# Expert weight loads issued only once the transfer two places back has landed

## The chip, the cores and the metric

The kernel runs on one core of one Trainium2 chip. The metric is the device time of one execution in microseconds (us), lower is better. The core has five engines with an instruction queue each: TensorE (PE in the profile, its weight loads PEld), VectorE (DVE), ScalarE (ACT), GpSimd (POOL) and SyncE (SP). SP computes nothing here: it issues transfers, which sixteen DMA engines carry out. An instruction waits for others through semaphores, and a transfer adds 16 to its semaphore once it has landed.

## The reference

An encoder layer over 1536 tokens of width 1024 (one sequence of 512, one of 1024), all in float32. RMS norm and one input projection feed two token mixers (bidirectional retention with 8 heads, and latent attention with 4 heads), whose outputs go through one output projection and are added to the input. Then a mixture of experts, and a last RMS norm. Cut to what matters here:

```
gate   = softmax over 4 groups, top 1;  softmax over its 8 experts, top 2
expert e: y = (silu(x @ w_g[e]) * (x @ w_u[e])) @ w_d[e]      # 32 experts, w_g, w_u: 1024 x 512, w_d: 512 x 1024
x      = x + sum over the token's two experts of gate * y
```

Each of the three matrices of an expert is 2 MB, so the 32 experts bring 201 MB from HBM.

## The kernel before, in words

Two phases stand ahead of the experts: the projections and mixers (to about 710 us of the span), and `phase_mix`, which applies the output projection, normalises the rows, routes the tokens and writes lists of tokens by expert. `phase_mix` also issues the first loads of expert weights: all three matrices of expert 0, and of expert 1.

`phase_experts` then takes blocks n = 0, 1, 2, ... of up to 128 tokens of one expert each. With these inputs there are 32 blocks, one for each expert. The blocks go in pairs: r = n // 2, half = n % 2. The loop over r is a loop on the chip with a register as its counter, with its first and last pairs written out. Every product is made in three passes (`three_passes`, L96 to L98): each operand is split into a high and a low part, and high x high, high x low and low x high are added. So each weight matrix m (0 gate, 1 up, 2 down) goes through these steps:

- SP issues its load from HBM into `raw[half][m]` (`load`, L1793). It first waits for `used(m)`: `s_gate`, `s_up` or `s_y` of block n - 2, that is, for TensorE to have finished with the matrix two blocks back, whose low part lay in the same memory. SP takes them in the order gate n, up n, down n - 1. A number of an expert is read from memory into a register with `expert(n)` (L2263) once for each call of the outer `load`.
- ScalarE waits for the landing (`s_raw[half][m]`) and for TensorE to be done with the matrix of block n - 1, then rounds the matrix into `w_hi[m]` (`upper`, L1799). There is one `w_hi` for each m.
- VectorE subtracts, for the low part `w_lo[half][m]` (`lower`, L1804), in place for even blocks.
- TensorE multiplies: gate n and up n (`take_in`), transposes of the next block's rows (L2414), down of block n - 1 (`give_out`) with the transposes of the hidden rows of block n between its parts (L2444).

Between these lie the smaller steps of a block: copies of the transposed rows (L2495, L2565), the gate function (L2532), the product of the hidden rows (`hidden`, L2579), and the scaled outputs (`take_y`, L2502 and L2572). GpSimd gathers the rows of each block from `h_rows` (L2309) and adds the results to `x_mid` in HBM (L2318), both by indirect DMA, on another DMA queue (q0 in the profile) than SP's (q1).

Nothing before the change limits how many weight transfers are under way, apart from the memory they go to. After the last loads SP waits for the results, brings the rows of `x_mid` back (L2285) and stores the outputs (L2290).

`settle_waits` adds 1 to a semaphore for which nobody waits.

Of the kernel before, what the change touches and what calls it, by code (L numbers as in the profile page):

```python
# [87 lines left out]
def settle_waits(eng, tick):  # L88


    eng.sem_inc(tick, 1)
# [2099 lines left out]
def phase_experts(nc, block, sems, split, plain, acc, ex, w_exp, h_rows, table, s_tick, x_mid, g_final, out, s_normed, count_blocks,  # L2191
# [4 lines left out]
    with ExitStack() as ctx:  # L2196
# [16 lines left out]
        s_raw, s_whi, s_wlo = ex.s_raw, ex.s_whi, ex.s_wlo  # L2213
# [21 lines left out]
        def last_pair(eng):  # L2235
            return eng.value_load(n_pairs[0:1, 1:2], min_val=0, max_val=(MORE + 1) // 2) + (NE // 2 - 1)
# [14 lines left out]
        @block.sync  # L2251
        def _(sp):
            sp.wait_ge(s_normed, TILES)
            sp.dma_start(g_row[:], g_final.partition_broadcast(P)).then_inc(s_const, 16)

            def load(n, half, pieces):
                e = expert(n)
                for m in pieces:
                    sp.wait_ge(ex.used(m), n - 1)
                    ex.load(sp, w_exp, e, m, half)  # L2260

            def expert(n):
                return n if isinstance(n, int) else sp.value_load(blocks[0:1, 0, bass.ds(n, 1)], min_val=0,  # L2263
                                                                  max_val=NE - 1)

            def step(r, half):
                n = 2 * r + half
                load(n, half, (0, 1))
                load(n - 1, 1 - half, (2,))

            load(2, 0, (0, 1))
            step(1, 1)
            sp.wait_ge(ex.s_pairs, 1)
            last = last_pair(sp)
            with sp.Fori(2, last) as r:
                for half in range(2):
                    step(r, half)
            for half in range(2):
                step(last, half)
            load(2 * last + 1, 1, (2,))  # L2280
            for half in range(2):
                sp.wait_ge(s_store[half], 16 * last)

            def fetch(j):
                sp.dma_start(x_place[j // 2][:, span(j)].rearrange("p (t n) -> p t n", t=2),  # L2285
                             x_mid[2 * j:2 * j + 2].rearrange("t p n -> p t n")).then_inc(s_xmid[j], 16)

            def keep(i):
                sp.wait_ge(s_out, i + 1)
                sp.dma_start(out[order[i]], x_sum[order[i]]).then_inc(s_kept, 16)  # L2290

            for j in (2, 3, 0, 1):
                fetch(j)
            sp.wait_ge(s_gate, 2 * last + 2)
            for j in (4, 5):
                fetch(j)
            for i in range(TILES):
                keep(i)
            sp.wait_ge(s_kept, 16 * TILES)
            sp.wait_ge(s_late_out, 32)  # L2300
# [452 lines left out]
```

## Time and profile before

| | us |
|---|---|
| median of 3 runs | 1536.94 |
| lowest and highest run | 1536.84, 1539.42 |
| the profiled execution's own time | 1536.46 |
| its span in the profile | 1535.0 |
| PE busy | 1404.0 (91%) |
| DVE busy | 1085.5 (71%) |
| ACT busy | 859.4 (56%) |
| POOL busy | 407.6 (27%) |
| DMA queue q1 (SP's), share of the 16 engines' span | 47.7% |
| DMA queue q0 (GpSimd's), share | 10.6% |

A busy share is of the whole span. The stages have different limits, so the rows below are taken from stretches of it. A row such as `acc<-shared,split` names what is written and from what; "L98" is line 98 of the kernel. In the DMA rows a time to landing runs from the issue on SP to the moment at which all parts have arrived.

### The profile page before, as it was taken

To read this page: it belongs to the slowest core of one execution; us is meant where nothing else is said; L and a number is where in the kernel's file an instruction comes from. 1 tells how busy PE (TensorE), PEld (TensorE's weight loads), DVE (VectorE), ACT (ScalarE), POOL (GpSimd) and SP (SyncE) were. 2 spreads that over 40 slices of the span, in tenths; PEclk is the share of its full clock that TensorE was granted. 3 is DMA by queue.
4 is the path that set the end of the run, shared out by engine and by line. 5 is a ranking of instruction groups with operands and counts; after the bars stand their busy time and mean duration, and the time that the engine had idled before them with its cause. 6 is when DMAs were issued, how large, how long until landed. Compare 5 with 4: busy or idle time off the path is not lost.

```text
span 1535.0 us, 23095 instructions
## 1 busy us (share of the span) xinstructions
PE 1404.0 (91%) x8472; PEld 1159.4 (76%) x8472; DVE 1085.5 (71%) x1526; ACT 859.4 (56%) x1029; POOL 407.6 (27%) x280
## 2 busy tenths in 40 slices
PE   5999899999978899986999959999999999999982
PEld 4788788888866777875888747888888777777771
DVE  4766765544456667663566768989998888888876
ACT  5644444433355555542444447777777777777764
POOL 2000111111132000000122243556654443444321
PEclk9999999999999999997999969999999999999996
DMA  8344412112311100013565558999999999999977
GB/s 272 118 152 145 161 66 103 68 65 83 103 42 49 58 25 28 15 49 116 171 247 211 197 196 305 390 392 393 387 392 385 378 367 375 370 379 381 380 270 292
DMA packets 63242, 329.12 MB, mean 214 GB/s; under 512 B 11862, under 2 KB 18406, under 8 KB 50882
## 3 DMA queue, kind: packets, MB, share of 16 engines
q1 hardware_dynamic: 45906, 278.60, 47.7%
q0 software_dynamic: 17264, 49.56, 10.6%
q8 instruction: 45, 0.74, 0.2%
q14 instruction: 27, 0.22, 0.0%
HBM read 285.06 MB, written 51.80 MB: 219 GB/s over the span
## 4 chain that ended last, share of the span: by engine, by line
PE 30%; DMA 13%; issue 4%; DVE 4%; ACT 2%; POOLq 0%; DVEq 0%; POOL 0%; SPq 0%; ACTq 0%
PE acc L96 9%; PE acc L98 9%; PE acc L97 9%; DMA plain<-in_w_gate 4%; DMA plain<-in_w_down 4%; DMA odd_gate<-in_w_gate 3%; ACT shared L1799 1%; PE acc L2414 1%; DVE even_lo L1804 1%; PE acc L2444 1%; PE acc L1994 1%; DVE plain L2617 1%; DMA s_x_mid<-plain 1%; DMA s_h_rows<-plain 1%; PE acc L2005 1%
## 5 line engine op out<-in xcount | busy, mean ns | idle before, releaser
L96 PE MATMUL acc<-shared,split 128*128 128x512 f32 x952 | 382.2, 401 | 16.8 <-DVE split L2062 11.4
L98 PE MATMUL acc<-shared,split 128*128 128x512 f32 x952 | 373.7, 393 | 0.0
L96 PEld LDWEIGHTS acc<-shared,split 128*128 128x128 f32 x952 | 180.9, 190 | 53.9 <-DVE split L2062 11.6
L1804 DVE TENSOR_TENSOR even_lo<-plain,shared 128x4096 fp32r<-128x4096 f32 x48 | 211.6, 4420 | 7.1 <-ACT shared L1799 6.3
L98 PEld LDWEIGHTS acc<-shared,split 128*128 128x128 f32 x952 | 180.3, 189 | 38.7
L96 PE MATMUL pa<-shared,a_xT_hi 128*128 128x512 f32 (+1 forms) x480 | 193.6, 403 | 16.2 <-DVE a_w_lo L736 14.0
L1799 ACT CAST shared<-plain 128x4096 fp32r<-128x4096 f32 x48 | 174.3, 3633 | 36.1 <-DMA plain<-in_w_up 14.5
L98 PE MATMUL pa<-shared,a_xT_lo 128*128 128x512 f32 (+1 forms) x480 | 187.0, 390 | 0.0
L97 PE MATMUL acc<-even_lo,split 128*128 128x512 f32 x384 | 150.6, 392 | 0.0
L1804 DVE TENSOR_TENSOR split<-odd_rest,shared 128x4096 fp32r<-128x4096 f32 x31 | 137.0, 4421 | 6.0 <-ACT shared L1799 5.8
L2309 POOL DMA_INDIRECT plain<-s_h_rows,plain x32 | 130.3, 4072 | 21.1 <-issue 11.8
L1799 ACT CAST shared<-odd_rest 128x4096 fp32r<-128x4096 f32 x31 | 112.7, 3634 | 26.7 <-DMA odd_rest<-in_w_up 14.9
L97 PE MATMUL acc<-shared,split 128*128 128x512 f32 x320 | 126.3, 395 | 0.0
L96 PEld LDWEIGHTS pa<-shared,a_xT_hi 128*128 128x128 f32 x480 | 91.4, 190 | 36.3 <-issue 11.0
L2318 POOL DMA_INDIRECT s_x_mid<-plain x30 | 48.3, 1611 | 260.4 <-DVE plain L2572 239.6
L97 PE MATMUL pa<-a_w_lo,a_xT_hi 128*128 128x512 f32 (+1 forms) x288 | 111.2, 386 | 0.0
L98 PEld LDWEIGHTS pa<-shared,a_xT_lo 128*128 128x128 f32 x480 | 91.3, 190 | 17.5
L2342 POOL COPY plain<-plain 128x1 f32<-128x1 f32 x28 | 99.1, 3541 | 0.0
L97 PE MATMUL acc<-split 128*128 128x512 f32 x248 | 96.7, 390 | 0.0
L1471 ACT CAST c_pT_hi<-pa 128x512 fp32r<-128x512 f32 x80 | 45.2, 589 | 74.8 <-PE pa L1310 74.8
L97 PEld LDWEIGHTS acc<-even_lo,split 128*128 128x128 f32 x384 | 72.8, 190 | 14.3
L97 PE MATMUL pa<-shared,a_xT_hi 128*128 128x512 f32 x192 | 75.6, 394 | 0.0
(334 smaller groups left out, 2732.0 us busy)
## 6 DMA issues: line engine op xcount, KB each, us to landing
plain<-in_w_gate SPq DMA_DIRECT2D x16, 2048.0 KB, 19.6
plain<-in_w_up SPq DMA_DIRECT2D x16, 2048.0 KB, 20.4
plain<-in_w_down SPq DMA_DIRECT2D x16, 2048.0 KB, 20.3
odd_rest<-in_w_down SPq DMA_DIRECT2D x16, 2048.0 KB, 19.7
odd_gate<-in_w_gate SPq DMA_DIRECT2D x16, 2048.0 KB, 20.2
odd_rest<-in_w_up SPq DMA_DIRECT2D x16, 2048.0 KB, 21.3
a_x_turned<-in_x_turned SPq DMA_DIRECT2D x24, 512.0 KB, 3.5
a_x_row<-in_x SPq DMA_DIRECT2D x12, 512.0 KB, 4.9
```

The source lines that it names most:

```text
L96: pe.matmul(out, st_hi, mv_hi, start=first, stop=False)
L97: pe.matmul(out, st_hi, mv_lo, start=False, stop=False)
L98: return pe.matmul(out, st_lo, mv_hi, start=False, stop=last)
L1471: nc.scalar.copy(pT3_hi[:, 4 * i:4 * i + 4, j * P:(j + 1) * P], pt[:, c * 512:(c + 1) * 512].rearrange("p (k i) -> p k i", k=4)).then_inc( ...
L1799: eng.copy(self.w_hi[m], self.raw[half][m][:, 0:4096]).then_inc(self.s_whi[m], 1)
L1804: eng.tensor_tensor(self.w_lo[half][m], self.raw[half][m][:, 0:4096], self.w_hi[m].bitcast(F32), ALU.subtract).then_inc(self.s_wlo[m], 1)
L1994: ins = pe.transpose(pt[:, k * P:(k + 1) * P], x2[:, half, k:D:KD], ident[:])
L2005: ins = pe.matmul(pr[some, 0:NG + NE], hT[:, k * P + some.start:k * P + some.stop], w_r[:, k, :], start=k == 0, stop=k == KD - 1, tile_pos ...
L2309: pool.indirect_dma_start(out=xg[half][:], out_offset=None, in_=h_rows, in_offset=bass.IndirectOffsetOnAxis(ap=index, axis=0), bounds_chec ...
L2318: pool.indirect_dma_start(out=x_rows, out_offset=bass.IndirectOffsetOnAxis(ap=index, axis=0), in_=y_sb[half][:], in_offset=None, bounds_ch ...
L2342: nc.gpsimd.tensor_copy(gate[half], lists[:, n, 1:2].bitcast(F32)).then_inc(s_copied, 1)
L2414: ins = pe.transpose(px[:, k * P:(k + 1) * P], xg[half][:, k:D:KD], ident[:])
```

## The change

SP gets a helper `landed(count, half, m)`, which waits until `count` loads of matrix m into that half have landed. In `step` it stands ahead of each of the three loads, and the two loads of one call are parted into two calls.

```diff
+            def landed(count, half, m):
+
+                sp.wait_ge(s_raw[half][m], 16 * count)
+                settle_waits(sp, s_tick)
+
             def step(r, half):
                 n = 2 * r + half
-                load(n, half, (0, 1))
+                landed(r + half, 1 - half, 1)
+                load(n, half, (0,))
+                landed(r, half, 2)
+                load(n, half, (1,))
+                landed(r + 1, half, 0)
                 load(n - 1, 1 - half, (2,))
```

The order of the loads is gate n, up n, down n - 1. So gate n now waits for the landing of up n - 1, up n for that of down n - 2, and down n - 1 for that of gate n: each for the one two places back. The loads of gate 2 and up 2 ahead of the loop, and that of the last down matrix behind it, have no such wait. The waits for `used(m)` stay.

## Rows read from the trace of the kernel before

**Rows 1.** The page's section 2: the span in 40 slices of 38.4 us.

```profile
DMA  8344412112311100013565558999999999999977
GB/s 272 118 152 145 161 66 103 68 65 83 103 42 49 58 25 28 15 49 116 171 247 211 197 196 305 390 392 393 387 392 385 378 367 375 370 379 381 380 270 292
```

**Rows 2.** Waits of SP's queue, whole span: us in total, times, longest.

```profile
SPq L1793 <- PE acc L98: 529.0, 91, 27.3
```

**Rows 3.** Stretches of one block: span, then PE, PEld, DVE, ACT, POOL busy, clock, DMA share, GB/s.

```profile
948.79:966.54 17.75, 17.75 (x86) 14.88 (x85) 16.33 (x9) 13.44 (x9) 10.62 (x5) 1.00 0.99 360
1126.31:1144.07 17.76, 17.76 (x86) 14.89 (x85) 16.34 (x9) 13.45 (x9) 10.31 (x4) 1.00 1.00 388
1293.13:1312.19 19.06, 18.24 (x86) 14.87 (x85) 16.33 (x8) 13.62 (x9) 7.13 (x4) 1.00 0.98 352
```

**Rows 4.** Waits from 940 to 1155 us, those of L1799 for a matrix.

```profile
ACT shared L1799 <- DMA plain<-in_w_gate: 0.6, 1, 0.6
ACT shared L1799 <- DMA plain<-in_w_up: 0.3, 1, 0.3
```

**Rows 5.** The same from 1160 to 1430 us, first and last of six.

```profile
ACT shared L1799 <- DMA odd_rest<-in_w_up: 13.0, 7, 2.1
...
ACT shared L1799 <- DMA plain<-in_w_gate: 7.0, 7, 1.5
```

**Rows 6.** The chain that ended last: start, us, what.

```profile
1156.38 20.50 DMA plain<-in_w_down
...
1198.82 20.82 DMA plain<-in_w_gate
...
1274.10 21.48 DMA plain<-in_w_gate
...
1295.69 3.66 ACT shared L1799
...
1299.89 3.81 issue
...
1306.35 0.24 PE acc L98
...
1306.76 21.24 DMA plain<-in_w_down
...
1444.36 21.02 DMA odd_gate<-in_w_gate
```

**Rows 7.** Line 1793 from 930 to 931 us: a matrix on an empty queue.

```profile
L1793 SPq DMA_DIRECT2D odd_gate<-in_w_gate x1: 328/328/328, 930.9 to 930.9; - x1
...
DMA to landing us min/median/max: 8.0/8.0/8.0
```

**Rows 8.** Line 1793 at 984.3, 989.6 and 1002.0 us: one load in each answer.

```profile
L1793 SPq DMA_DIRECT2D plain<-in_w_gate x1: 333/333/333, 984.3 to 984.3; - x1
...
DMA to landing us min/median/max: 11.7/11.7/11.7
...
L1793 SPq DMA_DIRECT2D plain<-in_w_up x1: 333/333/333, 989.6 to 989.6; - x1
...
DMA to landing us min/median/max: 12.2/12.2/12.2
...
L1793 SPq DMA_DIRECT2D odd_gate<-in_w_gate x1: 333/333/333, 1002.0 to 1002.0; - x1
...
DMA to landing us min/median/max: 12.3/12.3/12.3
```

**Rows 9.** DMA from 1000 to 1150 us: totals, SP's queue, the two indirect transfers.

```profile
DMA packets 5959, 58.67 MB, mean 391 GB/s; under 512 B 1144, under 2 KB 1144, under 8 KB 2789
...
q1 hardware_dynamic: 3565, 51.92, 84.1%
...
s_x_mid<-plain POOLq DMA_INDIRECT x9, 12.6
plain<-s_h_rows,plain POOLq DMA_INDIRECT x9, 14.6
```

**Rows 10.** DMA from 1200 to 1456 us.

```profile
DMA packets 9835, 95.76 MB, mean 374 GB/s; under 512 B 2041, under 2 KB 2041, under 8 KB 4640
```

**Rows 11.** Line 2263, the reading of an expert's number: min/median/max ns.

```profile
L2263 SPq FUSED_REGOPS  x86: 46/152/159, 944.9 to 1458.5; - x86
L2263 SPq TENSOR_LOAD <-plain x57: 263/272/432, 944.6 to 1458.2; - x57
```

## The prediction, made before the changed kernel ran

> **What bounds the kernel now.** I read the page's slices first. From the 26th slice, about 960 us, to the 38th the DMA engines are marked 9 in every slice and move 367 to 393 GB/s [rows 1]. That is the expert stage, and the only place where the change acts. Second, what SP waits for: all 91 waits ahead of a weight load end with a matmul, none with a transfer [rows 2]. So a load goes out as soon as its memory is free.
>
> Third, single blocks. At 949 us and at 1126 us a block takes 17.75 us, and PE is busy in all of it: PE is the bound. At 1293 us a block takes 19.06 us, with PE busy for 18.24 of it [rows 3]. Fourth, the waits for a matrix: up to 1155 us ScalarE waited twice for one, 0.9 us in all [rows 4]. From 1160 us on it waits for every kind of matrix, seven times each for up to 1.5 or 2.1 us [rows 5]. The bound has passed from PE to the transfers.
>
> Fifth, the chain of waits says why. In the late part it runs through a transfer of 21.48 us, the rounding (3.66 us), VectorE (3.81 us), the last down matmuls of a block, and the next transfer, which that freed (1306.35 to 1306.76) [rows 6]. A transfer on an empty queue lands after 8.0 us [rows 7]; at 984 us it takes 11.7, at 1002 us 12.3 [rows 8], at 1156 us 20.50 and from then on 20.8 to 21.5 [rows 6]. The queue in front grows until PE is held back.
>
> How fast do they land? Gate 6 is issued at 984.3 and lands at 996.0 [rows 8]; down 14, 29 matrices later, at 1156.38 + 20.50 = 1176.9 [rows 6]. That is 180.9 / 29 = 6.24 us for each. Gate 31, 46 matrices later, lands at 1444.36 + 21.02 = 1465.4 [rows 6]: 288.5 / 46 = 6.27 us. Three of these are 18.7 to 18.8 us, more than the 17.75 that PE needs. The issues agree: gate 18 at 1198.82 and gate 31 at 1444.36 lie 13 blocks apart, 18.89 us each. So from about 985 us the transfers are the slower of the two. PE lives on the lead of the first loads until about 1160 us, and then 15 blocks take 1.14 us more than PE alone would.
>
> **Where the change binds.** Up to 1000 us hardly: gate 7 was issued at 1002.0, and up 6, which it will have to wait for, landed at 989.6 + 12.2 = 1001.8 [rows 8]. Later landing times exceed two spacings (12.5 us), so the wait binds on nearly each of the 3 x 25 loads from gate 7 to down 30. At 1274.10 the loads under way, with that one, are 21.5 / 6.27 = 3.4; after the change two. Its issue moves later by about 21.5 - 12.5 = 9 us.
>
> **What that costs, part by part.** A load issued later need not land later. If transfers are carried out one behind the other, gate n lands one spacing after the matrix in front of it, as before, provided that it is ready when that one is through. After the landing of the one two places back comes: the wait's end and the tick, reading the expert's number (0.27 + 0.15 us [rows 11], and some small register work), so some 0.7 us to the issue. Then the fixed part of a transfer. On SP's queue 51.92 MB took 84.1% of 16 engines in 150 us [rows 9], so a matrix of 2.10 MB takes 150 x 0.841 x 2.10 / 51.92 = 5.1 us of all engines, and 8.0 - 5.1 = 2.9 us are fixed [rows 7]. Together 3.6 us. In front stands one whole matrix, with its share of gathers 6.24 us from landing to landing: 2.6 us to spare. In the short gap of rows 8 (996.0 to 1001.8) 5.8 us stand against 3.6. So I take nothing.
>
> The trace of before has a stretch that ran nearly by the new rule: gate 6, up 6, down 5 and gate 7 went out with only one load still under way. Gate 6 landed at 996.0, gate 7 at 1002.0 + 12.3 = 1014.3: three spacings of 6.1 us [rows 8], no slower than 6.24 and 6.27.
>
> The bounds of this term, for 75 loads. Above: if the two loads under way shared the engines and landed together, a pair would take 2 x 5.1 + 3.6 = 13.8 us, 6.9 for each: 0.63 x 75 = 47 us more. Below: if all held-up blocks ran at PE's 17.75 us, 15 x 1.14 = 17 us less. I take 0, which the stretch in rows 8 is nearest to.
>
> The rest is small. **SP's added work**: three waits, three ticks and one more reading of a number in each block, about 0.6 us, on an engine that waited 529 us in this line [rows 2]; where it stands behind a landing it is in the 3.6 us above. What queues behind a waiting load on SP is only the next load, which goes to memory that is needed later still; the fetches of `x_mid` come after the last load, down 31, which waits for PE as before. GpSimd's queue and its gathers are not passed. **The lead at the start** is not touched, as the wait doesn't bind before 1000 us. PE, ACT and DVE execute the same instructions in the same order.
>
> The sum: 1536.46 (the profiled execution's own time; its span is 1535.0) + 0 = 1536.5. The median of the runs is 0.5 above it, so **1537.0 us**.
>
> The Trainium skill, DMA: Bandwidth & Descriptors, section "Queues, rings and completion order", says that each DMA engine takes its queues by turns. By that rule a shorter queue of SP's doesn't quicken GpSimd's gathers. The gathers landed after 14.6 us and the adds after 12.6 in the middle part [rows 9]; neither is in the chain, so the sum is the same either way.
>
> **Rivals.** First, slower: **engines that run dry.** The wait ends with the slowest of the 16 engines. If others finish their part of a matrix several us ahead of it, they finish the next one too before the new load reaches them, and stand idle; a deeper queue let them go on. It decides the time where the spread exceeds the 2.6 us to spare and the idle engines are not the same ones each time (an engine that is always early loses nothing that counts). A DMA share of 1.00 with 3.4 loads under way says nothing on the spread; against it stand the 6.1 us of rows 8. Price, as an estimate from the spacings: the gap of one matrix in three lengthened by 0.5 us (the short gap of 5.8 us against 3.6 and a spread of 2.7), 25 x 0.5 = 12.5 us: 1549.5. The Trainium skill, same page, section "Why a DMA increments its semaphore by 16 and not by 1", says that the engines finish independently and that the semaphore counts them all, which is the condition of this rival; no row shows the spread.
>
> Second, faster: **fewer transfers under way run faster.** With two to three and a half under way (1000 to 1150 us) the engines moved 391 GB/s [rows 9], with 3.4 (1200 to 1456 us) 374 GB/s [rows 10]. If the depth were the cause, 391 would hold: 18.89 x 374 / 391 = 18.07 us for a block, 0.82 x 15 = 12 us less, 1525. Against it: the matrices landed at 6.24 and 6.27 us, nearly the same, so the higher rate of the middle part mostly filled the growing queue.
>
> Third, **the wait never binds**, since landings precede the freeing of memory: also 1537. Rows 6 speak against it: 21 us exceed 12.5.
>
> **How the numbers follow.** No change of the landings 0.50, the wait that never binds 0.03, engines that run dry 0.30, quicker transfers 0.17. A measurement tells changes over about 0.2%, 3.1 us. Of the first, 0.05 may fall out on the slower side; of the slower rival 0.03 stay within 3.1 us, of the faster one 0.03. So faster 0.14, same 0.54, slower 0.32. The range reaches from half of the faster rival to the whole of the slower one, 1530 to 1550; without rivals 1534 to 1541.
>
> **What the profile after would show.** Right: the waits of L1793 end with transfers, some 70 of them; the time to landing of a matrix from 1050 us on is 12 to 13 us, not 16 to 21; gate 18 to gate 31 still 18.8 to 19.0 us a block; PE held back from the same place on, about 1160 us. Engines that ran dry: spacings over 6.4 us, a DMA share below 0.98, ScalarE's waits for matrices starting before 1155 us. Quicker transfers: blocks of 18.5 us or less in the late part. The prediction is wrong if spacings move by more than 0.04 us (3.1 / 75).

## The result and the profile after

| | before | changed |
|---|---|---|
| median, us | 1537.62 (8 runs) | 1544.18 (8 runs) |
| lowest and highest | 1536.33, 1539.99 | 1538.77, 1548.56 |
| profiled execution, us | 1536.46 | 1545.74 |
| its span, us | 1535.0 | 1544.1 |

The ratio is 1.0039, with a 95% interval of 1.0021 to 1.0056. The change makes the kernel slower by some 6 us. The forecast was 1537.0 and no change; 1544.2 lies within the range up to 1550 but outside the forecast's own 1534 to 1541.

First, what SP waits for, in the changed kernel, whole span (us in total, times, longest). L91 is the tick behind each new wait.

```profile
SPq L1793 <- PE acc L98: 85.1, 13, 27.4
SPq L91 <- DMA plain<-in_w_up: 79.9, 15, 9.8
SPq L91 <- DMA odd_rest<-in_w_down: 75.7, 14, 6.0
SPq L91 <- DMA plain<-in_w_down: 72.2, 14, 6.5
SPq L91 <- DMA odd_gate<-in_w_gate: 67.3, 15, 5.5
SPq L91 <- DMA odd_rest<-in_w_up: 65.3, 14, 5.7
SPq L91 <- DMA plain<-in_w_gate: 63.7, 14, 5.6
```

Before, all 91 waits ended with a matmul [rows 2]. Now 13 do; the six groups of L91 hold 86 waits that end with a transfer. So the change does what it says, and binds on more loads than the 75 forecast: ten of the 86 waits end before 1000 us, most of them with a shorter wait for a matmul behind. From gate 6, issued at 988.5 us, to down 30 each load follows such a landing directly, 78 in a row.

The chain that ended last in the changed kernel (start, us, what), at the place of [rows 6]:

```profile
1260.54 11.33 DMA plain<-in_w_up
...
1271.88 0.02 SPq L91
...
1272.04 0.27 SPq L2263
...
1272.31 0.03 issue
1272.33 0.15 SPq L2263
...
1272.75 11.51 DMA odd_gate<-in_w_gate
...
1285.14 12.69 DMA plain<-in_w_down
```

PE, ACT and DVE are gone from it. It now goes from a transfer to its landing, through SP's reading of an expert's number, to the next load. From the landing at 1260.54 + 11.33 = 1271.87 to the issue at 1272.75 are 0.88 us. I call this the **lag**. A chain of this form doesn't yet show that the lag is paid: a load that is issued 0.88 us later may still find a transfer in front of it.

How fast the matrices land, by line 1793 at 1006.8 and at 1463.8 us, one load in each answer (gate 7 and gate 31):

```profile
L1793 SPq DMA_DIRECT2D odd_gate<-in_w_gate x1: 338/338/338, 1006.8 to 1006.8; - x1
...
DMA to landing us min/median/max: 12.0/12.0/12.0
...
L1793 SPq DMA_DIRECT2D odd_gate<-in_w_gate x1: 338/338/338, 1463.8 to 1463.8; - x1
...
DMA to landing us min/median/max: 11.5/11.5/11.5
```

Gate 7 lands at 1018.8 and gate 31, 72 matrices on, at 1475.3: 456.5 / 72 = 6.34 us for each. Before, the same two landed at 1014.3 [rows 8] and 1465.4 [rows 6]: 451.1 / 72 = 6.265 us. The difference is 0.075 us for each matrix, 5.4 us over these 72. That is nearly the whole loss. The profiled executions lie 9 us apart, more than the medians do, because gate 3, ahead of the loop with the new waits, already went out at 934.8 in place of 930.9 [rows 7]. Such scatter between executions is why small effects below are read from timed ratios.

Two stretches of the changed kernel (span, then PE, PEld, DVE, ACT, POOL busy, clock, DMA share, GB/s), and the second in the kernel before:

```profile
1000.00:1150.00 150.00, 149.64 (x706) 124.90 (x705) 133.61 (x66) 112.86 (x68) 78.02 (x25) 1.00 1.00 376
1200.00:1456.00 256.00, 245.51 (x1132) 200.47 (x1131) 218.18 (x108) 181.35 (x108) 94.16 (x47) 1.00 0.99 372
...
1200.00:1456.00 256.00, 244.99 (x1142) 200.77 (x1140) 221.82 (x109) 183.88 (x108) 113.51 (x48) 1.00 1.00 374
```

The middle part moves 376 GB/s, not 391 [rows 9]; the late part 372, not 374 [rows 10]. Of the waits of L1799 for a matrix from 940 to 1155 us these are the longest two of six:

```profile
ACT shared L1799 <- DMA plain<-in_w_down: 2.1, 1, 2.1
ACT shared L1799 <- DMA odd_rest<-in_w_up: 2.0, 1, 2.0
```

All six kinds together are 8.7 us in 7 waits; before it was 0.9 us in 2 [rows 4]. The lead is used up earlier.

### The profile page after: what moved, and what is told of

It is laid out like the page before. It is cut to its first block, busy times and chain, and to the rows that moved or that the text cites. A ratio compares the mean times of both kernels' runs of the same rounds, so it can differ in the third digit from the quotient of the medians.

```text
span 1544.1 us, 23321 instructions
## 1 busy us (share of the span) xinstructions
PE 1409.2 (91%) x8472; PEld 1162.8 (75%) x8472; DVE 1085.8 (70%) x1526; ACT 859.3 (56%) x1029; POOL 383.0 (25%) x280
## 4 chain that ended last, share of the span: by engine, by line
DMA 31%; PE 16%; DVE 2%; issue 2%; SPq 1%; ACT 1%; POOLq 0%; POOL 0%; DVEq 0%; ACTq 0%
DMA plain<-in_w_down 10%; DMA odd_gate<-in_w_gate 10%; DMA plain<-in_w_up 10%; PE acc L96 5%; PE acc L97 4%; PE acc L98 4%; SPq L2263 1%; PE acc L1994 1%; ACT shared L1799 1%; DMA s_h_rows<-plain 1%; PE acc L2005 1%; DVE plain L2626 0%; DMA plain<-s_h_rows,plain 0%; PE acc L2423 0%; DVE split L1804 0%
## 5 line engine op out<-in xcount | busy, mean ns | idle before, releaser
L96 PE MATMUL acc<-shared,split 128*128 128x512 f32 x952 | 382.7, 402 | 18.5 <-DVE split L2062 11.3
L96 PEld LDWEIGHTS acc<-shared,split 128*128 128x128 f32 x952 | 181.4, 191 | 57.1 <-DVE split L2062 11.6
L96 PE MATMUL pa<-shared,a_xT_hi 128*128 128x512 f32 (+1 forms) x480 | 193.7, 403 | 16.8 <-DVE a_w_lo L736 14.5
L1799 ACT CAST shared<-plain 128x4096 fp32r<-128x4096 f32 x48 | 174.2, 3632 | 46.5 <-DMA plain<-in_w_up 18.1
L1799 ACT CAST shared<-odd_rest 128x4096 fp32r<-128x4096 f32 x31 | 112.6, 3633 | 34.7 <-DMA odd_rest<-in_w_up 18.9
L2351 POOL COPY plain<-plain 128x1 f32<-128x1 f32 x28 | 75.5, 2696 | 0.0
```

The costliest lines, as they stand in the source:

```text
L96: pe.matmul(out, st_hi, mv_hi, start=first, stop=False)
L1799: eng.copy(self.w_hi[m], self.raw[half][m][:, 0:4096]).then_inc(self.s_whi[m], 1)
L2351: nc.gpsimd.tensor_copy(gate[half], lists[:, n, 1:2].bitcast(F32)).then_inc(s_copied, 1)
```

## The experiments

**Theory A**: the 16 DMA engines don't end together; a load that comes too long after a landing finds some of them already drained, and what they lose is sometimes not made up. **Theory B**: the new instructions on SP cost by themselves. **Theory C**: what is lost is the lead that engines could build up, in proportion to the depth of the queue, and a lag of a microsecond is covered. Later D and E were added.

### Three under way, and the same waits without effect

`k_three` waits for the landing three places back.

```diff
-                landed(r + half, 1 - half, 1)
+                landed(r + half, 1 - half, 0)
                 load(n, half, (0,))
-                landed(r, half, 2)
+                landed(r + half, 1 - half, 1)
                 load(n, half, (1,))
-                landed(r + 1, half, 0)
+                landed(r, half, 2)
                 load(n - 1, 1 - half, (2,))
```

> Each load waits for the landing of the load three places back, so at most three matrices are under way. Theory A, engines run dry (some of the 16 engines finish their part early and stand idle until the new load reaches them): a third matrix in the queue covers that, so the late part goes back to about 18.9 us a block and the ratio to the kernel before to 1.000 (0.998 to 1.001). Theory B, the waits and ticks on SP themselves cost: as the changed kernel, 1.003 to 1.005. Theory C, what is lost is the lead that engines could build up over the slowest one, in proportion to the depth: between, 1.001 to 1.003.

`k_six` waits for the landing six places back.

```diff
-                landed(r + half, 1 - half, 1)
+                landed(r, half, 0)
                 load(n, half, (0,))
-                landed(r, half, 2)
+                landed(r, half, 1)
                 load(n, half, (1,))
-                landed(r + 1, half, 0)
+                landed(r - 1 + half, 1 - half, 2)
                 load(n - 1, 1 - half, (2,))
```

> Each load waits for the landing of the load six places back, which has always landed: the same instructions on SP as the changed kernel, and no load held up. Theories A and C: 1.000 (0.998 to 1.001). Theory B: 1.003 to 1.005, as the changed kernel.

`k_six`: 1.0007 (0.9992 to 1.0021). Its SP queue waits for matmuls alone again, in the 91 waits of the kernel before:

```profile
SPq L1793 <- PE acc L98: 501.0, 91, 27.5
```

Theory B falls: where no load is held up, the waits, the ticks and the third reading of a number cost nothing that can be measured. `k_three`: 1.0014 (0.9996 to 1.0032). The transfers in its chain, 18.8 us apart:

```profile
1261.69 17.89 DMA odd_gate<-in_w_gate
...
1280.55 17.89 DMA plain<-in_w_gate
...
1299.32 17.77 DMA odd_gate<-in_w_gate
```

Here too a landing and then SP lead to the next load (1261.69 + 17.89 = 1279.58, issue at 1280.55), and yet it costs little or nothing. Taken alone this run can't part A from C, since its interval holds both.

### The lag made shorter and longer

`k_hoist` reads the number before the wait; `put` waits for `used(m)` and issues.

```diff
-                landed(r + half, 1 - half, 1)
-                load(n, half, (0,))
-                landed(r, half, 2)
-                load(n, half, (1,))
-                landed(r + 1, half, 0)
-                load(n - 1, 1 - half, (2,))
+                e = expert(n)
+                landed(r + half, 1 - half, 1)
+                put(e, n, half, 0)
+                landed(r, half, 2)
+                put(e, n, half, 1)
+                e = expert(n - 1)
+                landed(r + 1, half, 0)
+                put(e, n - 1, 1 - half, 2)
```

> Two under way as in the changed kernel, but the expert's number is read before the wait for the landing, so that a load is issued some 0.4 us after the landing and not 0.9 us. Theory A with the lag on the path of the idle engines: 0.5 us less idle at each of some 75 loads for the engines concerned, so half of the loss or more comes back, 1.001 to 1.002. Theory C: the lag is covered, 1.003 to 1.005 as the changed kernel. Theory B: a little less than the changed kernel, 1.003.

`k_late` adds two readings behind each wait.

```diff
                 sp.wait_ge(s_raw[half][m], 16 * count)
                 settle_waits(sp, s_tick)
+                for _ in range(2):
+                    sp.value_load(blocks[0:1, 0, 0:1], min_val=0, max_val=NE - 1)
```

> Two under way as in the changed kernel, with two more readings of a register between the landing and the issue, so that the issue comes about 1.9 us after the landing in place of 0.9. Theory A: the idle time of the engines that run dry grows by 1 us at each of 75 loads where they bound, 20 to 75 us in all, 1.015 to 1.05. Theory C: as the changed kernel or up to 1.007. Theory B: two readings more in each wait, 1.005 to 1.007.

Measured: `k_hoist` 1.0018 (1.0002 to 1.0034), `k_late` 1.0082 (1.0058 to 1.0106). The chain gives the lags. In `k_hoist`:

```profile
1269.83 11.91 DMA odd_gate<-in_w_gate
...
1281.95 13.06 DMA plain<-in_w_down
```

1269.83 + 11.91 = 1281.74, the issue 0.21 us later. In `k_late`:

```profile
1262.33 10.12 DMA plain<-in_w_up
...
1274.45 11.74 DMA odd_gate<-in_w_gate
```

1272.45 to 1274.45, 2.0 us. The loss rises with the lag, as A says. C had it at 1.007 at most, which the interval of `k_late` still holds; the longer lags below leave C no room. But the loss rises by 0.0043 (6 us) for one more microsecond, not by the 20 to 75 us that I had expected of A: the size was missed.

The changed kernel and `k_hoist` then ran again on one chip, as `k_again` and `k_hoist2`.

> The changed kernel again, beside the next one on the same chip. Theory A: 1.003 to 1.005, and more than the next one by 0.001 to 0.003. If both are equal, the lag between 0.2 and 0.9 us costs nothing, and what the depth of two costs is something else than late arrival.

> The number read ahead of the wait (lag 0.2 us), again, beside the changed kernel. Theory A: 1.000 to 1.002, below the changed kernel. Otherwise the same ratio as the changed kernel.

They came to 1.0041 (1.0022 to 1.0060) and 1.0014 (1.0003 to 1.0025), medians 1544.05 and 1540.85 us. The order is the same both times. The intervals overlap, so that 0.7 us of lag cost some 3 us is likely, not certain; that 2.0 us cost more than 0.2 is plain.

### A longer lag still, and on one kind of load alone

`k_mid` is `k_late` with four readings, `k_later` with six.

> Two under way, four more readings ahead of every load: lag about 3.0 us. The loss so far was 1.0018 at 0.2 us, 1.0039 at 0.9, 1.0082 at 1.9 and 1.031 at 4.0. Theory A with a cover of 3.3 us (the mean spacing of 6.3 less the fixed 2.9) and a small part of the gaps that are shorter than the mean: 1.009 to 1.013, still on the flat part. A straight line from 1.9 to 4.0 us gives 1.020.

> Two under way, with six more readings between the landing and the issue: a lag of about 4.0 us in place of 0.9. Theory A (a load that arrives after some engine has drained costs that engine the difference; 2.9 us fixed part + lag against the time of the transfer in front, 5.7 to 6.8 us): 2.9 + 4.0 = 6.9 us is now more than nearly every transfer in front, so the loss per load grows steeply, to 25 to 60 us beyond the kernel before, 1.016 to 1.04. Theory D (the loss goes straight with the lag, 0.0018 at 0.2 us, 0.0039 at 0.9, 0.0082 at 1.9, so 0.0043 for each us, whatever stands in front): 1.017 to 1.018.

`k_mid` came to 1.0218 (1.0196 to 1.0240), twice what I had expected of A and near the straight line; `k_later` to 1.0312 (1.0276 to 1.0347). In `k_mid` the lag is 3.2 us:

```profile
1290.29 9.33 DMA odd_gate<-in_w_gate
1299.64 0.02 SPq L91
...
1302.81 12.09 DMA plain<-in_w_down
```

In `k_later` it is 4.1 us (1293.19 + 9.51 = 1302.70, issue at 1306.81), and a gate matrix lands after 7.87 us, no more than one on an empty queue, 8.0 us [rows 7]:

```profile
1280.67 7.87 DMA plain<-in_w_gate
...
1293.19 9.51 DMA odd_rest<-in_w_down
...
1306.81 10.40 DMA odd_rest<-in_w_up
```

The late parts (columns as above), of `k_mid`:

```profile
1200.00:1456.00 256.00, 233.10 (x1067) 187.91 (x1066) 208.67 (x102) 170.65 (x102) 76.01 (x41) 1.00 0.95 351
```

And of `k_later`:

```profile
1200.00:1456.00 256.00, 231.42 (x1060) 187.06 (x1060) 205.23 (x101) 170.79 (x102) 67.22 (x42) 1.00 0.95 348
```

A DMA share of 0.95 in both: here the engines do stand idle. The curve, with two under way:

| lag, us | ratio | us more than before |
|---|---|---|
| 0.2 | 1.0018, 1.0014 | 2 to 3 |
| 0.9 | 1.0039, 1.0041 | 6 |
| 2.0 | 1.0082 | 13 |
| 3.2 | 1.0218 | 34 |
| 4.1 | 1.0312 | 48 |

The last column is the ratio less 1, times 1537. Up to 2.0 us each microsecond costs about 6 us; beyond it (34 - 13) / 1.2 and (48 - 34) / 0.9, about 16 to 18.

`k_lag_up` and `k_lag_down` have four readings ahead of one kind of load only. The new argument `lag` of `landed` is the number of readings:

```diff
-                landed(r, half, 2)
+                landed(r, half, 2, 4)      # k_lag_up; 0 at the other two
```

```diff
-                landed(r + 1, half, 0)
+                landed(r + 1, half, 0, 4)  # k_lag_down; 0 at the other two
```

> Two under way, and four more readings (about 2.1 us) ahead of the up loads alone, which go out while a gate matrix is transferred, the quickest of the three (5.7 us from landing to landing in the changed kernel). Lag of up loads 3.0 us: 2.9 + 3.0 = 5.9 us against 5.7. Theory A: nearly the whole price of lateness sits here, 8 to 25 us beyond the changed kernel, 1.009 to 1.02. Theory D: a third of the loads with 2.1 us more, 0.003 on top of 0.0039, 1.007.

> The same four readings ahead of the down loads alone, which go out while an up matrix is transferred (6.4 us from landing to landing). 2.9 + 3.0 = 5.9 against 6.4. Theory A: little, 1.004 to 1.007, and less than with the lag on the up loads. Theory D: 1.007, the same as there.

The chain of `k_lag_up`, and then that of `k_lag_down`, at one such load each:

```profile
1249.90 14.51 DMA plain<-in_w_down
...
1267.44 9.02 DMA plain<-in_w_up
...
1254.37 11.57 DMA plain<-in_w_gate
...
1269.23 10.37 DMA odd_rest<-in_w_down
```

These are lags of 3.0 us (1249.90 + 14.51 = 1264.41) and 3.3 us (1254.37 + 11.57 = 1265.94). What A said of the up loads was missed, and what D said of both; A's 1.004 to 1.007 for the down loads is not excluded. The ratios are 1.0041 (1.0019 to 1.0063) and 1.0032 (1.0017 to 1.0047), those of the changed kernel. Some 3 us ahead of one load in three, up or down, cost nothing further that can be measured, though on all loads 3.2 us cost 34. The gate loads were not tried. The late part of `k_lag_up`:

```profile
1200.00:1456.00 256.00, 245.17 (x1136) 200.65 (x1137) 219.35 (x111) 184.88 (x109) 95.48 (x47) 1.00 0.97 375
```

The share has fallen to 0.97, yet 375 GB/s are moved, as before. So some idle time of engines costs nothing. Engines that are ahead of the last one can lose a little once in a block and make it up, but not at every load; that would fit `k_lag_up`, `k_lag_down` and `k_mid`. The last part of the next section looks at how far ahead they are.

### Depth against lag, and one under way

`k_later_three` joins the six readings of `k_later` with the wait three places back.

> Three under way, with the six extra readings between each landing and the issue (lag about 4.0 us), which with two under way gave 1.031. Theory A (a late load costs only where the engines have drained): two transfers stand in front, some 12.5 us against 2.9 + 4.0 = 6.9 us, so the lag is covered and the ratio is that of three under way without it, 1.000 to 1.002. Theory E (the readings on SP themselves, or the shift of the issues against the rest of the block, slow the transfers): most of the 1.031 stays, 1.015 or more.

0.9994 (0.9980 to 1.0008). The lag that cost 48 us with two under way costs nothing with three. The readings behind a wait, the later issue, and the transfers' being held up at all (with the readings, Theory E) are thereby out: only too little work in front of a late load costs. It is in the chain all the same:

```profile
1262.83 14.64 DMA odd_gate<-in_w_gate
...
1281.82 14.37 DMA plain<-in_w_gate
...
1300.40 14.44 DMA odd_gate<-in_w_gate
```

1277.47 to 1281.82 are 4.35 us of SP in the chain that ended last, and they are free. The issues lie 18.99 and 18.58 us apart.

`k_one` waits for the landing just before.

```diff
-                landed(r + half, 1 - half, 1)
+                landed(r, half, 2)
                 load(n, half, (0,))
-                landed(r, half, 2)
+                landed(r + 1, half, 0)
                 load(n, half, (1,))
-                landed(r + 1, half, 0)
+                landed(r + 1, half, 1)
                 load(n - 1, 1 - half, (2,))
```

> Each load waits for the landing of the one just before it, so one matrix is under way. Nothing covers the fixed part and the lag: 8.0 + 0.9 = 8.9 us or more for a matrix, 26.6 us or more a block against 18.1 to 18.9 before, over some 27 blocks: 200 to 260 us more, 1.13 to 1.17. That gives the fully exposed price by which the 6 us of the changed kernel are to be measured. If the ratio stays below 1.10, transfers are quicker alone than in company and the fixed part was taken too large.

1.1591 (1.1559 to 1.1623), 245 us more, as expected.

```profile
1270.09 7.99 DMA odd_rest<-in_w_up
...
1278.88 7.69 DMA plain<-in_w_down
...
1287.53 9.20 DMA plain<-in_w_gate
...
1297.53 7.76 DMA plain<-in_w_up
```

A matrix alone takes 7.7 to 8.0 us to land. The gate matrix took 9.2; from 1287.6 to 1296.5 us, beside it, GpSimd's queue moved 0.37 MB, beside the up matrix that follows, from 1297.6 to 1305.2 us, 0.19 MB. This is the price with no cover: the second matrix under way takes away 239 of 245 us, and the third leaves nothing that can be measured.

The traces hold one thing more, which no line of a profile view shows: the times of the sixteen increments of each load's semaphore. The sixteenth is the landing. Medians over the loads issued from 1200 to 1456 us with all sixteen on record, in us from the issue:

| | eighth increment | ninth | sixteenth |
|---|---|---|---|
| before | 10.0 | 20.7 | 21.4 |
| `k_three` | 9.3 | 17.4 | 18.1 |
| `k_later_three` | 9.5 | 11.9 | 14.5 |
| `k_hoist` | 9.4 | 11.3 | 12.1 |
| changed | 8.9 | 10.8 | 11.5 |
| `k_late` | 8.7 | 9.3 | 11.1 |
| `k_mid` | 8.5 | 8.8 | 10.8 |
| `k_later` | 8.6 | 8.8 | 9.5 |
| `k_one` | 7.1 | 7.2 | 8.0 |

In the kernel before, half of the increments came 11 us ahead of the other half. I take an increment for one engine's part: then one half of the engines has hardly anything queued in front of a load, at any depth, and the landing is that of the other half. The distance had grown load by load (from first to last increment 2.7 us for the load issued at 984.3 us, 7.7 us at 1055.3, 13.0 us at 1156.4), so the late half must be much the same engines each time; that is inferred, as the increments name no engine. What the early half idles is thus free as long as it stays ahead. In the changed kernel it is 2 us ahead, in `k_mid` and `k_later`, where the loss is steep, no longer at all. By the records of the packets, fewer than eight were being carried for 1.6% and 2.8% of the time from 1000 to 1456 us in these two, for 0.6% in `k_lag_up`, where it cost nothing further that can be measured, and for 0.0% in the changed kernel and `k_late`. With fewer than eight, engines of the late half idle too. So the steep part of the curve goes with the late half running dry; that it is the cause is likely, not shown. Where the smaller loss at 0.9 and 2.0 us arises these records don't tell.

No version is clearly faster than the kernel before; `k_later_three` at 0.9994 has an interval that holds 1.

## Why the prediction came out as it did

**What bounds the stage** held. The transfers are the slower side from about 1000 us, the landings set the pace, and the time moved with the landings (0.075 us x 72 = 5.4 us of some 6).

**Where the change binds** held: from about 990 us, on 78 loads in place of the 75 forecast, and in the chain above a load lands after 11.3 to 12.7 us in place of 21.

**"So I take nothing"** is the step that failed. The term was sized at 0 and measured about 6 us, 0.08 us a load. By the prediction's own mark, spacings that move by more than 0.04 us, it was wrong there. The working had the lag right (0.7 us forecast, 0.88 measured), and the fixed part of a transfer agrees with `k_one`. What failed was to set their sum, 3.6 us, against the spacing of landings, 6.24 us, as if the 16 engines were one queue. By that rule nothing is lost up to a lag of 6.3 - 2.9 = 3.4 us. But loss is seen at 0.9 us, is twice as large at 2.0, and is 34 us at 3.2. A landing is the end of the last engine's part. The increments show that the engines are not one queue: at a landing in the changed kernel one half of them has been through with that load for 2 us and more, and has that much less in front.

**The stretch in rows 8** misled me. It showed three spacings of 6.1 us with two loads under way. A loss of 0.075 us in each would have been 0.2 us there, which four landings can't show, and at that time the queue had only begun to fill: the sixteen increments of gate 6 lay 2.7 us apart, those of a load after 1200 us 11.6 to 14.7 us. It excluded the far bound (6.9 us a load), not the small one, and for a term that is multiplied by 75 the small one decides.

**The rival "engines that run dry"** was right in kind: slower, bought back by more in front of a load, growing with the lag. Its price was 12.5 us against some 6, and its place, the short gap of one matrix in three, was wrong: `k_lag_up` put 2.1 us of lag at just that load and lost nothing more. Of its marks, the earlier waits of ScalarE came; the share below 0.98 and spacings over 6.4 us did not, as the loss was half as large. Its condition was met in part: the spread exceeds the 2.6 us to spare (4.2 us for the gate matrix issued at 1272.75), but it seems to be mostly the same half that is early, which by the rival's own exception costs nothing. The Trainium skill, DMA: Bandwidth & Descriptors, section "Why a DMA increments its semaphore by 16 and not by 1", says that the engines of a transfer finish independently and that only the full count means landed. This case's trace agrees: that gate matrix had its first increment 7.3 us after the issue and its sixteenth after 11.5 us.

**The rival "fewer under way run faster"** fell: 376 and 372 GB/s against 391 and 374. As argued, the 391 filled a growing queue.

**What SP does beside** cost nothing, as forecast (`k_six`).

**Still open**: which engines form the late half and why, where the loss of 6 us at a lag of 0.9 us arises when the late half still has a load in front of it, and whether the late half running dry alone makes a lag at every load cost far more than three times a lag at one in three.

## What to carry to other kernels

Here a limit on outstanding transfers was free only while what stood in front of a new one covered the fixed part and the issuing lag with room to spare; the mean spacing of landings overstated that cover. One more 2 MB matrix in the queue made even 4 us of lag free. If the limit must be tight, do the reading of registers ahead of the wait, not between the landing and the issue; here that was probably worth 3 us. And a small loss for each load, times the number of loads, is to be bounded from a long stretch, not from four landings.

## What the runs showed of the hardware

With the queue full, how deep it was made no difference to the pace: 0.9994 to 1.0014 at three matrices, 1.0007 without a limit that binds (3.4 on average). In the late part a DMA share of 0.97 moved as much (375 GB/s) as one of 1.00 (374), and at a lag of 3.0 us on one load in three the loss was that of 0.9 us throughout: idle time of DMA engines is no loss in itself. Half of a matrix's sixteen increments came 11 us ahead of the rest in the late part before the change, so a landing time tells of the later half alone. And the landing time of a matrix says how much is queued before it, 21 us, 18, 14.4 or 11.5 at nearly one pace, not how fast it moves.
